# The end of a sparse attention in a new order, Silu made from Exp, and an output that ends token tile by token tile

## What was changed

In the attention: (1) the PE list moves `cmp_w2_k` ahead of the values of s3, `scores_of("cA")` ahead of the second half of the compression product, the turn of cB ahead of the value products of c0 and c1, and all four compressed value products ahead of the first output product. (2) Silu, which ACT made in one instruction, is made as (a + b) / (1 + exp(-(a + b))): ACT makes the exponential, DVE adds 1, inverts and multiplies, and for the values ACT copies the result out. (3) The DVE list is put in another order: the low parts of chunks 14 and 15 are made behind the compressed branch. At the end of the kernel: (4) both halves of the last product go through the calls `tile_square`, `tile_mix` and `tile_x`, which earlier layers already use, each token tile on its own; the last two chunks of weights are multiplied for tile 0 first and then for tile 1; the output leaves with four stores of 128 rows by 512 columns.

```diff
 # order of banks
-... ("w2", "v"), ("PV", "c0"), ("PV", "c1"), ("T", "cB"))
+... ("w2", "v"), ("T", "cB"), ("PV", "c0"), ("PV", "c1"))
 # SyncE
-            sp.wait_ge(post_done, 4 * TT)
-            sp.dma_start(io["out"].rearrange("(t p) d -> p t d", p=P), x[:]).then_inc(y_out, 16)
-            sp.wait_ge(y_out, 16)
+            for t in range(TT):
+                for half in range(2):
+                    cols = slice(half * WW, (half + 1) * WW)
+                    sp.wait_ge(*((post_done, 3 * TT + t + 1) if half else (x_half, 3 * TT + t + 1)))
+                    sp.dma_start(io["out"][t * P:(t + 1) * P, cols], x[:, t, cols]).then_inc(y_out, 16)
+            sp.wait_ge(y_out, 16 * 2 * TT)
 # GpSimd
-            post(3)
+            for t in range(TT):
+                pool.wait_ge(mean_in, 3 * TT + t + 1)
+                g.tensor_tensor(rstd[:, t:t + 1], psum1[:, t:t + 1], mhalf[:, 0:1], ALU.pow).then_inc(mean_pow, 1)
 # ScalarE
-                    a.activation(hidk[:, sub, :]..., turned_hidden(bank, sub), ACT.Silu,
-                                 bias=peb[:, 0, sub:sub + 1]).then_inc(cmp_hid, 1)
+            def hidden_exp(j):
+                act.wait_ge(cmp_b, j + 1)
+                for sub in range(2):
+                    a.activation(hide[:, j, sub, :]..., turned_hidden(bank, sub), ACT.Exp,
+                                 scale=-1.0, bias=npeb[:, j, sub:sub + 1]).then_inc(cmp_e, 1)
             def hidden_v():
...
+                    act.wait_ge(hidv_out, sub + 1)
...
-                                     src[:, :, h].broadcast_to([P, 2, 2, N_CMP]), ACT.Silu, bias=peb[:, 1, sub:sub + 1]
+                                     src[:, :, h].broadcast_to([P, 2, 2, N_CMP]), ACT.Copy).then_inc(cmp_hid, 1)
...
             exps_of("w3")
+            hidden_exp(0)
+            turned_out("s3")
             stage_hi(14)
-            turned_out("s3")
-            hidden_k()
             stage_hi(15)
             exps_of("cA")
             turned_out("w3")
+            hidden_exp(1)
             hidden_v()
...
-            stage_hi(16)
             ys_hi_of(2)
             ys_hi_of(3)
+            stage_hi(16)
...
-            post(3, "ffn_out_1", (6, 5), fjunk, 1)
+            (split_hi of the same chunks; tile_square(3, "ffn_out_1", half, t, fjunk) for both tiles of each half)
 # VectorE
-                v.tensor_copy(peb[:, j, 0:2], bank[:, HD:HD + 81:80]).then_inc(cmp_b, 1)
+                chain(v.tensor_copy(peb[:, j, 0:2], bank[:, HD:HD + 81:80]))
+                v.tensor_scalar(npeb[:, j, :], peb[:, j, :], -1.0, None, ALU.mult).then_inc(cmp_b, 1)
+            def silu_factor(j):
+                dve.wait_ge(cmp_e, 2 * j + 2)
+                r = hide[:, j].rearrange("p s n -> p (s n)")
+                chain(v.tensor_scalar(r, r, 1.0, None, ALU.add))
+                chain(v.reciprocal(r, r))
+            (hidden_k and hidden_v: silu_factor, then two scalar_tensor_tensor (bank + peb) * r)
...
             raw_take(0)
-            stage_lo(13)
+            split_lo_half(dve, START["nsa"] + 13, 0)
+            cmp_bias(0)
+            split_lo_half(dve, START["nsa"] + 13, 1)
+            hidden_k()
+            cmp_k_take()
             probs_take("w3")
-            cmp_bias(0)
-            stage_lo(14)
-            cmp_k_take()
-            stage_lo(15)
-            raw_take(1)
             scores_take("cA")
-            cmp_bias(1)
+            raw_take(1)
             probs_take("cA")
+            cmp_bias(1)
+            hidden_v()
             scores_take("cB")
-            cmp_v_take()
             probs_take("cB")
-            for i in range(2):
-                y_add(i)
-                ys_lo_of(i)
-            stage_lo(16)
+            cmp_v_take()
+            stage_lo(14)
+            y_add(0)
+            ys_lo_of(0)
+            y_add(1)
+            ys_lo_of(1)
             ys_lo_of(2)
             ys_lo_of(3)
+            stage_lo(15)
+            stage_lo(16)
...
-            post(3, "ffn_out_1", (6, 5), mixed2, grow2, 1)
+            (split_lo of the same chunks; tile_mix for both tiles of the left half)
+            for t in range(TT):
+                tile_mix(3, "ffn_out_1", 1, t, mixed2, grow2)
+                tile_x(3, 3, "ffn_out_1", t, mixed2)
 # TensorE
-                for toks in ((0, 1),) if layer else ((0,), (1,)):
+                for t in range(TT):
                     for i in (3, 4):
-                        second_half(i, toks)
+                        second_half(i, (t,))
...
             cmp_half(1, 0)
+            cmp_w2_k()
             values_of("s3")
-            cmp_w2_k()
+            scores_of("cA")
             cmp_half(1, 1)
-            scores_of("cA")
             probs_turn("w3")
             turn_cmp(1)
             scores_of("cB")
+            probs_turn("cA")
             values_of("w3")
-            probs_turn("cA")
             cmp_w2_v()
+            probs_turn("cB")
             values_of("c0")
             values_of("c1")
-            probs_turn("cB")
-            out_product(0, (0,))
             values_of("c2")
             values_of("c3")
+            out_product(0, (0,))
             out_product(0, (1,))
```

More of the change, by code:

```diff
@@ L105 @@
              ("T", "w1"), ("S", "w2"), ("T", "s2"), ("S", "s3"), ("T", "w2"), ("S", "w3"), ("T", "s3"), ("turn", "k"),
-             ("w2", "k"), ("S", "cA"), ("T", "w3"), ("turn", "v"), ("S", "cB"), ("T", "cA"), ("w2", "v"), ("PV", "c0"),
-             ("PV", "c1"), ("T", "cB"))
+             ("w2", "k"), ("S", "cA"), ("T", "w3"), ("turn", "v"), ("S", "cB"), ("T", "cA"), ("w2", "v"), ("T", "cB"),
+             ("PV", "c0"), ("PV", "c1"))
 def nsa_work_banks():
@@ L160 @@
 RET_AT = [dict(v=0, q=2, k=3, g=4)] + [dict(q=0, k=1, v=2, g=4)] * 3
-POST_AT = {3: 0}
 NORMS = ["mix", "mlp", "ret", "ffn0", "nsa", "ffn1"]
@@ L300, in build @@
         rgh, rgl = arena_after(after_kv, ("rgh", [P, 2, 16, 66], F32R), ("rgl", [P, 2, 16, 66], F32R))
-        ysum, = arena_after(after_rg, ("ysum", [P, 2, 512], F32))
+        ysum, hide, npeb = arena_after(after_rg, ("ysum", [P, 2, 512], F32), ("hide", [P, 2, 2, 60], F32),
+                                       ("npeb", [P, 2, 2], F32))
         cp, vcb, he = arena_after(after_npt, ("cp", [P, 2, TT, 8, 32], F32), ("vcb", [P, 2, 2, P], F32),
@@ L338, in build @@
                                                  sem("up_lo"))
+        cmp_e, hidv_out = sem("cmp_e"), sem("hidv_out")
         kn_turned, keys_out = sem("kn_turned"), sem("keys_out")
@@ L360, in build @@
         ry_turned, yt_hi, yt_lo = sem("ry_turned"), sem("yt_hi"), sem("yt_lo")
-        post_sq, post_r, post_done = sem("post_sq"), sem("post_r"), sem("post_done")
+        post_sq, post_done = sem("post_sq"), sem("post_done")
         first_done = sem("first_done")
-        post_step = sem("post_step")
         grow_in = [sem(f"grow_in{i}") for i in range(5)]
@@ L409, in nsa_banks, with turned_hidden @@
             return [aux[:, bank, :] for bank, what, count in NSA_WORK[stage, b]]
+        def turned_hidden(bank, sub):
+            return bank[:, 80 * sub:80 * sub + HD].rearrange("p (g n) -> p g n", n=16)[:, :, 0:N_CMP]
         def nsa_out_of(engine, name):
@@ L852, in _ @@
                 g.tensor_tensor(small[:, 5, 0:2], small[:, 3, 0:2], mhalf[:, 0:2], ALU.pow).then_inc(ro_r, 1)
-            def post(n):
-                pool.wait_ge(post_step, POST_AT[n] + 1)
-                g.tensor_tensor(rstd[:], psum1[:], mhalf[:, 0:TT], ALU.pow).then_inc(post_r, 1)
             def tile_post(m):
@@ L1196, in _ @@
             yt_out(RET_HEADS - 1)
[L1198 to L1208, removed]
             def tile_square(n, name, cg, t, junk):
@@ L1350, in hold @@
                 a.activation(ysum[:, i], aux[:, 4 + i % 2, :], ACT.Copy).then_inc(y_held, 1)
[L1352 to L1359, removed]
+            def hidden_exp(j):
+                bank = nsa_banks("turn", "kv"[j])[0]
+                act.wait_ge(cmp_b, j + 1)
                 for sub in range(2):
-                    a.activation(hidk[:, sub, :].rearrange("p (g n) -> p g n", g=GROUPS), turned_hidden(bank, sub), ACT.Silu,
-                                 bias=peb[:, 0, sub:sub + 1]).then_inc(cmp_hid, 1)
+                    a.activation(hide[:, j, sub, :].rearrange("p (g n) -> p g n", g=GROUPS), turned_hidden(bank, sub), ACT.Exp,
+                                 scale=-1.0, bias=npeb[:, j, sub:sub + 1]).then_inc(cmp_e, 1)
             def hidden_v():
-                bank = nsa_banks("turn", "v")[0]
-                act.wait_ge(cmp_b, 2)
                 act.wait_ge(cleared, 3)
                 for sub in range(2):
-                    src = turned_hidden(bank, sub).rearrange("p (g h a) n -> p g h a n", g=2, h=2, a=1)
+                    act.wait_ge(hidv_out, sub + 1)
+                    src = hide[:, 1, sub, :].rearrange("p (g h a n) -> p g h a n", g=2, h=2, a=1)
                     for h in range(2):
```

(77 more changed lines are left out.)

## The program it belongs to

```python
def compress(t, pe, w1, w2):                      # keys and values
    blocks = t[:, blk_idx] + pe[:, None, :]       # 15 blocks of 32 tokens
    blocks = blocks.transpose(0, 1, 3, 2, 4).reshape(B, n_cmp, G, CMP_LEN * d)
    return jax.nn.silu(blocks @ w1) @ w2
...
s = jnp.einsum('bqgrd,bngd->bgrqn', qblk, kc32) + bias
p_c = masked_softmax(s, dist_c >= 0)
o_c = jnp.einsum('bgrqn,bngd->bqgrd', p_c, vc32)
o = gg[..., 0:1] * o_c + gg[..., 1:2] * o_s + gg[..., 2:3] * o_w
...
h = h + rms_norm_2(o @ w_out, mix_norm_post)
normed = rms_norm_2(h, ffn_norm_pre)
gate, up = jnp.split(normed @ w_in, 2, axis=-1)
h = h + rms_norm_2((silu(gate) * up) @ w_out, ffn_norm_post)     # the output
```

## The kernel as it stood

| what | value |
| --- | --- |
| time, median of 3 runs | 1212.15 us (1211.68 to 1213.42) |
| the profiled execution's own time | 1212.43 us |
| its span in the trace | 1210.3 us |
| PE busy | 1182.6 us, 98% of the span |
| DVE, ACT, POOL busy | 759.5, 602.0, 152.8 us |
| mean granted TensorE clock | 0.996 |
| sparse attention from its last window scores to its output projection | 960.0 to 994.8 us |
| ACT table loads between 969.0 and 984.7 us | 4, of 1.28 us each |
| last matmul starts | 1201.21 us |

### Its profile

One profiled execution on the slowest core, in us unless ns is written; L12 is line 12 of the kernel. 1 busy time (PEld: TensorE's weight loads), 2 busy tenths in 40 slices (PEclk: granted clock), 3 DMA queues, 4 the chain that ended last, 5 costly groups with the idle time before them and its releaser, 6 DMA issues.

```text
span 1210.3 us, 19340 instructions
## 1 busy us (share of the span) xinstructions
PE 1182.6 (98%) x7512; PEld 1050.4 (87%) x7512; DVE 759.5 (63%) x1061; ACT 602.0 (50%) x876; POOL 152.8 (13%) x176
## 2 busy tenths in 40 slices
PE   6999999998999999999999999999999989999997
PEld 6999999997988888888888888888899968888885
DVE  5767444476878544755436677764678867777742
ACT  6665563344544343543434554443577766444531
POOL 2000000052122000211010111110102101111100
PEclk9999999999999999999999999999999999999998
DMA  8455334444555654744445355555435234655440
GB/s 357 169 219 192 106 140 171 176 144 169 174 176 194 238 198 150 252 140 174 162 152 208 135 197 197 182 200 217 149 138 209 71 128 175 210 183 176 183 162 35
DMA packets 31975, 212.06 MB, mean 175 GB/s; under 512 B 4169, under 2 KB 4829, under 8 KB 7592
## 3 DMA queue, kind: packets, MB, share of 16 engines
q1 hardware_dynamic: 28936, 201.68, 46.4%
q0 software_dynamic: 2688, 9.26, 2.1%
q10 hardware_dynamic: 288, 0.23, 0.1%
HBM read 210.08 MB, written 1.08 MB: 174 GB/s over the span
## 4 chain that ended last, share of the span: by engine, by line
PE 86%; issue 6%; DVE 3%; ACT 2%; POOL 2%; DMA 1%; SPq 0%; DVEq 0%; POOLq 0%; ACTq 0%
PE acc L450 40%; PE acc L589 17%; PE acc L591 8%; PE aux L450 7%; PE acc L490 1%; PE acc L543 1%; PE acc L540 1%; PE acc L492 1%; PE acc L545 1%; PE acc L494 1%; POOL gate L799 1%; PE aux L2623 1%; PE aux L681 1%; PE aux L2252 1%; PE aux L2684 1%
## 5 line engine op out<-in xcount | busy, mean ns | idle before, releaser
L431 DVE TENSOR_TENSOR wl<-raw,wh 128x2048 fp32r<-128x2048 f32 x128 | 292.8, 2293 | 249.6 <-ACT wh L423 242.9
L423 ACT ACTIVATE wh<-raw 128x2048 fp32r<-128x2048 f32 x190 | 362.5, 1912 | 141.3 <-PE acc L450 110.0
L589 PE MATMUL acc<-hx,wh 128*128 128x512 f32 x864 | 305.4, 399 | 0.0
L591 PE MATMUL acc<-hx,wl 128*128 128x256 f32 x864 | 242.7, 281 | 0.0
L450 PE MATMUL acc<-hx,wh 128*128 128x256 f32 x1280 | 234.8, 285 | 1.7 <-DVE hx L666 1.7
L450 PEld LDWEIGHTS acc<-hx,wh 128*128 128x128 f32 x1280 | 200.6, 193 | 3.2 <-DVE wl L431 1.9
L589 PEld LDWEIGHTS acc<-hx,wh 128*128 128x128 f32 x864 | 162.4, 188 | 40.4
L450 PE MATMUL acc<-hx,wl 128*128 128x256 f32 x640 | 181.7, 284 | 0.0
L591 PEld LDWEIGHTS acc<-hx,wl 128*128 128x128 f32 x864 | 163.2, 189 | 0.0
L438 DVE TENSOR_TENSOR wl<-raw,wh 128x1024 fp32r<-128x1024 f32 x124 | 154.3, 1245 | 1.5 <-ACT wh L423 1.0
L450 PEld LDWEIGHTS acc<-hx,wl 128*128 128x128 f32 x640 | 123.4, 193 | 0.0
(11 more groups left out here) (395 smaller groups left out, 1939.0 us busy)
## 6 DMA issues: line engine op xcount, KB each, us to landing
raw<-in_stream SPq DMA_DIRECT2D x190, 1024.0 KB, 4.8
bias_b<-in_bias POOLq DMA_DIRECT2D x6, 512.0 KB, 4.9
grow<-in_grows POOLq DMA_DIRECT2D x4, 512.0 KB, 4.3
nbias<-strip POOLq DMA_DIRECT2D x4, 512.0 KB, 4.6
x<-in_x SPq DMA_DIRECT2D x2, 512.0 KB, 4.1
y<-x SPq DMA_DIRECT2D x1, 1024.0 KB, 3.9
s<-cums POOLq DMA_DIRECT2D x1, 512.0 KB, 5.9
decay<-in_decay POOLq DMA_DIRECT2D x1, 512.0 KB, 4.0
```

The costliest lines, as they stand in the source:

```text
L423: nc.scalar.activation(wh[:, s, :], raw[:, s, :], ACT.Copy).then_inc(hi_ready, 1)
L431: nc.vector.tensor_tensor(wl[:, s, :], raw[:, s, :], wh[:, s, :].bitcast(F32), ALU.subtract).then_inc(lo_ready, 1)
L589: nc.tensor.matmul(out[:, :], wh[:, s, cols], hx[:, k].rearrange("p a n -> p (a n)"), start=(k == 0), stop=False, skip_group_check=True)
L591: last = nc.tensor.matmul(out[:, 0:SEQ], wl[:, s, cols], hh[:, k, :], start=False, stop=(k == KT - 1), skip_group_check=True)
```

## On the chip

Run time stayed within half a per cent, down by 0.41%.

| | before | after |
| --- | --- | --- |
| time, median of 6 runs | 1212.79 us | 1208.26 us (1206.88 to 1208.49) |
| ratio to before | | 0.9959, 95% interval 0.9947 to 0.9971 |
| span of the profiled execution, and its own time | 1210.3, 1212.43 us | 1205.6, 1208.14 us |
| PE, DVE, ACT busy | 1182.6, 759.5, 602.0 us | 1184.4, 762.9, 597.2 us |
| mean granted TensorE clock | 0.996 | 0.998 |

The ratio is a gain of 5.0 us (3.5 to 6.4), and the medians differ by 4.5 us. Spans measured inside each trace show where it comes from. They do not depend on what happened earlier in the run: the same code ahead of the change put the scores of w3 anywhere from 959.4 to 961.5 us in the traces of this study.

What follows compares the result with a forecast made beforehand. PE was taken to bound nearly the whole kernel, except at the attention's end, where it waits for DVE, and after the last matmul. 1212.15 - 2.6 (attention) - 2.35 (tail) = 1207.2 us, range 1204.8 to 1209.8.

Steps and rivals of the forecast that it cites:

- The second pair of value products moves into PE's wait for the low parts of the first sums: End of the attention: PE's work stays the same, and 1.89 us of value products move into its wait for the sums.
- DVE loses 4.6 us of low parts in front of the compressed branch to a later place: Attention, DVE list: low parts made later; chunk 15's comes near 994.6 us, just ahead of its use.
- The output product's tile 1 starts 2.6 us earlier: End of the attention: token tile 1 starts near 992.2 us instead of 994.78, 2.6 us gained.
- Everything behind it shifts with it: Behind the attention's token tile 1: all work is PE-bound or shifts with it.
- The four table loads leave ACT, DVE gets short operations: Attention, Silu: four loads leave ACT, DVE gets about six short operations for each of two Silus; no separate term.
- One tile of additions instead of two, 1.05 us: Kernel's end, behind the last scale factor: DVE's additions fall from 2.48 to 1.42 us, 1.05 us gained.
- The smaller last store, 1.3 us: Kernel's end: last store carries a quarter of the 1 MB that took 3.9 us; gain between 0 and 2.9, taken as 1.3.
- The way to the other side: Attention: DVE runs 5 us later than reckoned, chunk 15 delays the second output chunk, time 1214.8 us; slower had chance 0.04.
- its terms for the end, 2.35 us: Kernel's end: 1.05 us from shorter DVE additions and 1.3 us from the smaller last store, 2.35 us together.

## Afterwards

### Why the prediction was right, and which terms were mis-sized

The prediction was 1207.2 us with a range of 1204.8 to 1209.8; the time is 1208.26 us. The main cause of the gain is two separate things: the end of the kernel, where the additions and the last store became smaller (3.2 us in the trace, 3.4 us when it was the only change), and a new order of work at the end of the attention, which takes waits from PE (2.3 us up to the second token tile of the output product).

- *The second pair of value products moves into PE's wait for the low parts of the first sums.* Right. With these 1.9 us put back between the two token tiles of the output product the kernel took 1211.82 us, 3.4 us over the changed one by the ratios to before. The loss is more than the 1.9 us: the low part of weight chunk 15 then came 0.85 us late, and behind PE's wait of 2.5 us the next twelve products took 1.0 us more, at a lower granted clock.
- *DVE loses 4.6 us of low parts in front of the compressed branch to a later place, and they come just in time.* Right, and as necessary as the first: with only these low parts put back ahead of the branch the kernel took 1209.97 us, 2.2 us over the changed one, as PE waited 2.0 us for the compression product. The two moves do not add up; in the traces the one undone costs 2.5 us and the other 1.8 us of the attention's 2.3 us. That both are needed is shown; whether the other moves of PE's list are needed too is not.
- *The output product's tile 1 starts 2.6 us earlier.* It was 2.26 us, measured from PE's last window scores, 0.3 us less than the term. The step counted the first low sum at 988.8 us; less the 0.9 us by which this execution was late from the start, it came at 989.0 us.
- *Everything behind it shifts with it.* Right: from the attention's output product to the kernel's last square both kernels take the same, 192.80 and 192.86 us.
- *The four table loads leave ACT, DVE gets short operations.* The sum gave this no term of its own, and that was right for the changed kernel only: with Silu as one ACT instruction in the new order the kernel took 1207.92 us, the same. In the old order Silu from Exp alone was slower than before, by 1.8 us (ratio 1.0015). From the bias copy to the product the chain over ACT and DVE takes 2.6 us, 0.9 us of it one reciprocal of 120 elements, and PE waited 1.6 us instead of 0.3 us; in the traced execution 1.6 us more went behind it, most of them at a granted clock of 0.72. In the changed kernel the bias copy stands between the two halves of a low part, so ACT's exponential runs beside the second half, and PE waits 0.4 us. The Trainium skill, ScalarE: Activation LUTs, section What ACT_TABLE_LOAD costs, has 1283 ns for the load and about 2.66 us with the drain for every switch to a different set. The trace agrees on the load (1.28 us) and not on the sum: the next activation starts 1.29 us after the load began, so a switch costs 1.3 us here.
- *One tile of additions instead of two, 1.05 us.* It was 1.26 us: from the last square to the last addition it is 3.03 us instead of 4.29 us. The additions alone are 1.06 us shorter; the rest is mostly the scale factor on POOL, 0.54 us for one value per partition where two took 0.72 us.
- *The smaller last store, 1.3 us, called an estimate between 0 and 2.9 us.* This is the term that was mis-sized most: it is 1.9 us. With one store of 1 MB behind the new additions the end of the kernel, from the last square on, was 7.41 us instead of 5.44 us, and the store landed 3.9 us after its issue instead of 2.0 us.
- *The way to the other side: DVE 5 us later than reckoned, and 1214.8 us.* It did not happen; the first low sum was 0.2 us late. Its price does not follow either: 5 us on top of 1207.2 us is 1212.2 us, and 1214.8 us comes out only when the 5 us are counted from a kernel without any gain in the attention.

In the traces 2.45 - 0.06 + 3.22 = 5.6 us were gained; the measured ratio gives 5.0 us (3.5 to 6.4). That the forecast of 4.95 us lies so close to 5.0 us is partly luck: its term for the attention was 0.3 us too large and its terms for the end, 2.35 us, were 0.9 us too small, while the measured gain is itself known only to 1.5 us either way.

### What to carry to other kernels

When one engine waits for a chain on another, look for work of the waiting engine that stands right behind the wait and needs nothing of it, and for work of the chain's engine that stands ahead of the chain and is needed only later; here it took both moves to get the gain. Four function table loads on ACT, which had idle time, cost nothing here, while the replacement of the first of them put 1.3 us of wait on PE as long as it stood in the old order: time the replacement in its place before trusting it. Behind the last matmul the whole chain counts (here 3.2 of the 5.6 us gained in the traces), so let the last store and the work ahead of it be small, and finish every other tile while the matmuls still run.

### What the runs showed of the hardware

PE can run slower behind a wait, so that the wait costs more than its length. In front of the attention's output product PE waited 2.0 to 2.5 us in three traces. Behind it the granted clock was 1.00 in one (the kernel before) and 0.66, over a stretch of 5 us, in two others (the new end alone, and the changed kernel with value products put back); in these two the half output chunk took 4.4 us instead of 3.4 us, with single matmuls at 0.63 us instead of 0.39 us. In the 5 us ahead PE was busy for 2.6 us in the kernel before, and for 2.6 and 2.4 us in the other two. The same code, with the same wait of 2.02 us, showed both clocks, so the wait alone does not decide it. The two levels are 1.2 and 2.4 GHz; the 0.66 is a mean over both. The Trainium skill, TensorE: Matmul & The Clock Gate, section What's actually happening, says that a hardware monitor sets the clock by how busy PE has been recently. The two stretches at 0.66 agree with it; why the kernel before kept 1.00 these traces do not show. In the execution with one store at the end the clock fell too (0.72 between 985 and 990 us, the value products 5.41 us instead of 3.72 us), but PE would have waited for the sums anyway, and the time from the last window scores to the second token tile stayed at 32.58 us, against 32.49 us: slack ahead of a wait absorbed it.

The store of 256 KB landed in 2.0 us and that of 1 MB in 3.9 us, so 768 KB more cost 1.9 us, about 0.41 MB per us, and what is left for no data is an estimated 1.4 us (2.0 less 0.63), from these two sizes alone. The Trainium skill, DMA: Bandwidth & Descriptors, section Anatomy of one DMA, gives for the path through GpSimd a fixed 2.0 us and 0.436 MB per us. The slope agrees with these two stores of SyncE's queue; by the page the small one would be an estimated 2.6 us, and it was 2.0 us.

The reciprocal on DVE grows steeply with its size: 0.20 us for 8 elements per partition, 0.25 us for 16 and 0.90 us for 120, where adding a constant to the same 120 took 0.22 us.
